# Attention's probabilities turned by products with a diagonal of reciprocals, ahead of the outputs of the pair before

### What does this kernel compute?

```python
def block_attention(q, k, v):
    ...
    scale = d ** -0.5
    def one_block(qi):
        s = jnp.einsum('bqhgd,bkhd->bhgqk', qi, k, preferred_element_type=F32) * scale
        p = jax.nn.softmax(s, -1).astype(v.dtype)
        return jnp.einsum('bhgqk,bkhd->bqhgd', p, v)
...
att_l = block_attention(q_l, jnp.concatenate([k_l, k_c], 1), jnp.concatenate([v_l, v_c], 1))
...
    att_c = block_attention(q_c, k_c, v_c)      # only where with_ctx_out, that is in the first layer
```

### What does the change do?

The probabilities are not scaled any more. VectorE scales the identity by the reciprocals of the sums instead, into one of two buffers of 128 columns, and waits before it for the turn that read the buffer two units earlier. TensorE turns the raw exponentials with an ordinary product whose weights are the probabilities and whose moving operand is that diagonal, in place of a transpose with the identity. And this turning of pair i-1 stands ahead of the outputs of pair i-2 in TensorE's order.

```diff
@@ pe_attention, in pass i
                 if i == 1:
                     pe_readout(pe, layer)
+                if 1 <= i <= n:
+                    for x in (2 * i - 2, 2 * i - 1):
+                        pe.wait_ge(at_p, base + x + 1)
+                        if x >= 2:
+                            pe.wait_ge(at_pt, base + x - 1)
+                        for s in range(units[x][3] // P):
+                            mm = pe.matmul(ps[:, 6 + x % 2, s * P:(s + 1) * P], probs[x % 4][:, s * P:(s + 1) * P], at_diag[x % 2],
+                                           start=True, stop=True)
+                        mm.then_inc(at_t, 1)
                 if i >= 2:
                     p = i - 2
...
                             if s == nk // P - 1:
                                 mm.then_inc(at_o, 1)
-                if 1 <= i <= n:
-                    for x in (2 * i - 2, 2 * i - 1):
-                        pe.wait_ge(at_p, base + x + 1)
-                        if x >= 2:
-                            pe.wait_ge(at_pt, base + x - 1)
-                        for s in range(units[x][3] // P):
-                            mm = pe.transpose(ps[:, 6 + x % 2, s * P:(s + 1) * P], probs[x % 4][:, s * P:(s + 1) * P], K("ident"))
-                        mm.then_inc(at_t, 1)
@@ dve_attention, for unit x
                     link(dve.reciprocal(at_small[:, 3, x:x + 1], at_small[:, 2, x:x + 1]))
-                    pr = probs[x % 4][:, 0:units[x][3]]
-                    dve.tensor_scalar(pr, pr, at_small[:, 3, x:x + 1], None, ALU.mult).then_inc(at_p, 1)
+                    if x >= 2:
+                        dve.wait_ge(at_t, base + x - 1)
+                    dve.tensor_scalar(at_diag[x % 2], K("ident"), at_small[:, 3, x:x + 1], None, ALU.mult).then_inc(at_p, 1)
@@ buffers
+        at_diag = [proj[:, MK, b * P:(b + 1) * P] for b in range(2)]
```

### Where does the old version spend its time?

One profiled execution on the slowest core, in us unless ns is written; L12 is line 12 of the kernel. 1 busy time (PEld: TensorE's weight loads), 2 busy tenths in 40 slices (PEclk: granted clock), 3 DMA queues, 4 the chain that ended last, 5 costly groups with the idle time before them and its releaser, 6 DMA issues.

```text
span 2007.7 us, 34066 instructions
## 1 busy us (share of the span) xinstructions
PE 1865.1 (93%) x14848; PEld 1632.5 (81%) x14848; DVE 1134.5 (57%) x1692; ACT 757.2 (38%) x1054; POOL 307.7 (15%) x270
## 2 busy tenths in 40 slices
PE   6999888999999979988999999999998999889998
PEld 3777555877888768857999999989987777789997
DVE  2644565554353338566555576556765666566654
ACT  3432563221122225355333443343454333344332
POOL 1011001999080010100000100002001111000000
PEclk8999999999999988898999999999999999999999
DMA  8154112565353222203555555544340111255552
GB/s 339 64 191 183 68 43 84 182 211 173 121 186 123 85 74 72 76 22 105 185 177 184 200 189 177 176 144 165 128 158 23 44 44 44 77 173 174 188 173 80
DMA packets 39605, 266.20 MB, mean 133 GB/s; under 512 B 4384, under 2 KB 4512, under 8 KB 11168
## 3 DMA queue, kind: packets, MB, share of 16 engines
q1 hardware_dynamic: 34560, 244.10, 35.2%
q0 software_dynamic: 4608, 16.78, 2.7%
q10 hardware_dynamic: 288, 3.15, 0.4%
HBM read 262.96 MB, written 1.05 MB: 131 GB/s over the span
## 4 chain that ended last, share of the span: by engine, by line
PE 78%; DVE 9%; POOL 5%; ACT 5%; issue 2%; DMA 1%; SPq 0%; ACTq 0%; DVEq 0%; POOLq 0%
PE ps L600 19%; PE ps L601 18%; PE ps L602 18%; PE ps L2751 3%; POOL work L1015 2%; DVE W L580 2%; PE ps L926 1%; PE ps L606 1%; PE ps L1555 1%; POOL work L1016 1%; PE ps L608 1%; PE ps L607 1%; PE ps L1342 1%; DMA ring<-w_ada_dram 1%; PE ps L2297 1%
## 5 line engine op out<-in xcount | busy, mean ns | idle before, releaser
L580 DVE TENSOR_TENSOR W<-ring,W 128x2048 fp32r<-128x2048 f32 (+2 forms) x194 | 439.5, 2267 | 260.6 <-ACT W L571 260.3
L571 ACT ACTIVATE W<-ring 128x2048 fp32r<-128x2048 f32 (+2 forms) x194 | 359.0, 1853 | 136.0 <-PE ps L602 129.0
L600 PE MATMUL ps<-h_lat,W 128*128 128x256 f32 x1056 | 301.9, 286 | 4.0 <-DVE h_lat L747 4.0
L601 PE MATMUL ps<-h_lat,W 128*128 128x256 f32 x1056 | 300.0, 284 | 0.0
L602 PE MATMUL ps<-h_lat,W 128*128 128x256 f32 x1056 | 299.9, 284 | 0.0
L600 PEld LDWEIGHTS ps<-h_lat,W 128*128 128x128 f32 x1056 | 203.6, 193 | 5.5 <-issue 4.6
L601 PEld LDWEIGHTS ps<-h_lat,W 128*128 128x128 f32 x1056 | 204.0, 193 | 0.3 <-issue 0.2
L602 PEld LDWEIGHTS ps<-h_lat,W 128*128 128x128 f32 x1056 | 203.9, 193 | 0.0
L699 POOL TENSOR_TENSOR work<-work 128x512 f32<-128x512 f32 (+1 forms) x48 | 48.7, 1014 | 997.4 <-ACT work L681 806.9
L600 PE MATMUL ps<-hidden_lat,W 128*128 128x256 f32 x528 | 150.4, 285 | 6.3 <-DVE hidden_lat L912 6.3
L601 PE MATMUL ps<-hidden_lat,W 128*128 128x256 f32 x528 | 150.2, 284 | 0.0
(11 more groups left out here) (387 smaller groups left out, 4207.0 us busy)
## 6 DMA issues: line engine op xcount, KB each, us to landing
ring<-w_up_dram SPq DMA_DIRECT2D x88, 1024.0 KB, 5.0
ring<-w_down_dram SPq DMA_DIRECT2D x43, 1024.0 KB, 4.9
ring<-w_ada_dram SPq DMA_DIRECT2D x32, 1024.0 KB, 6.0
work<-w_ada_dram POOLq DMA_DIRECT2D x32, 512.0 KB, 4.3
ring<-w_rkv_dram SPq DMA_DIRECT2D x13, 1024.0 KB, 5.0
ring<-w_fm_dram SPq DMA_DIRECT2D x10, 1024.0 KB, 4.9
ring<-w_out_dram SPq DMA_DIRECT2D x8, 1024.0 KB, 4.9
ring<-w_gates_dram SPq DMA_DIRECT2D x8, 1024.0 KB, 4.9
```

The source lines that it names most:

```text
L571: act.activation(slots[SLOT[s]][:, 0, 0:cols], ring[:, u % RING, 0:cols], ACT.Copy).then_inc(w_high, 1)
L580: dve.tensor_tensor(slots[SLOT[s]][:, 1, 0:cols], ring[:, u % RING, 0:cols], slots[SLOT[s]][:, 0, 0:cols], ALU.subtract).then_inc(w_low, 1)
L600: pe.matmul(o, slots[SLOT[s]][:, 0, at:at + cols], high, start=first, stop=False)
L601: pe.matmul(o, slots[SLOT[s]][:, 0, at:at + cols], low, start=False, stop=False)
```

### How fast was the old version?

| | before |
|---|---|
| device time, median of 3 runs (lowest to highest) | 2010.8 us (2003.0 to 2010.97) |
| profiled execution: its own time; span of the core | 2009.54 us; 2007.7 us |
| busy in the span: PE, DVE, ACT, POOL | 1865.1, 1134.5, 757.2, 307.7 us |
| mean granted TensorE clock | 0.968 |
| attention of the first layer, 225.60 to 285.48 us | 59.88 us: PE busy 43.18, DVE 47.53, ACT 42.30 us |
| attention of the second layer, 881.00 to 916.21 us | 35.21 us: PE busy 24.57, DVE 24.84, ACT 24.00 us |
| scaling of one unit (L1402), 48 in all | 352 ns at least, 486 ns median, 489 ns at most |

### What did the forecast say?

Attention passes were taken as bound by VectorE's answer, then turn and outputs: 10.1 + 4.5 = 14.6 us, plus 0.5 per stretch, less about 4, taken as +11 us. Predicted 2021.5 us, range 2012 to 2028.

### Faster or slower?

The kernel needs nearly the same time, 0.29% more.

The changed kernel takes 2015.99 us, median of 20 runs (2011.81 to 2020.68), against 2010.32 us of 20 runs before (2003.0 to 2015.17). The ratio is 1.0029, with a 95% interval of 1.0020 to 1.0037: slower by 0.29%, 5.7 us. The profiled execution has a span of 2014.0 us against 2007.7, and a mean granted TensorE clock of 0.969 against 0.968.

A forecast was written before the change was run, and what follows sets the result against it.

The forecast's parts named there:

- forecast 4.63: Pass on 512 keys: 2.56 us scores to transposes, 1.05 second unit's turn, 1.02 outputs; 0.84 us more than before.
- forecast 3.05: Pass on 256 keys: 1.90 us scores to transposes, less 0.07, plus 0.6 turn and 0.6 outputs; 0.56 us more.
- two loops tied: 512-key pass, 3.79 us: outputs wait for ScalarE's copies of earlier transposes; transposes wait for VectorE, 2.76 us after scores.
- What VectorE gave back: VectorE's scaling in a 512-key pass: 0.20 us returned, a diagonal taking 0.28 against 0.486.
- passes behind a weight split: One attention pass in each of the two stretches stands behind a weight split and adds 0.5 us each.
- starts and ends: Both attention stretches' starts and tails, where the turn no longer stands behind outputs, give back about 4 us.

### Why was the prediction right, and why the loss was half of its sum?

The prediction said slower, 2021.5 us in a range of 2012 to 2028; the kernel took 2015.99 us, 0.29% more than before (1.0020 to 1.0037). The main cause was as forecast: the outputs, moved behind a turn that waits for VectorE, lengthened a pass on 512 keys from 3.79 to 4.66 us and the attention by 10.66 us. The rest of the kernel, for which the forecast put down nothing, took 4.4 us less.

**The cause: the outputs left VectorE's shadow.** In each pass TensorE issues the scores of one pair of units (a unit is 128 queries of one head), and VectorE can finish the second unit of the pair before only after the maximum of those scores. Before, the outputs ran in that time. In the changed kernel they come behind the turn that waits for VectorE, and a pass on 512 keys went from 3.79 to 4.66 us (forecast 4.63), one on 256 keys from 2.49 to 3.08 us (forecast 3.05, where its terms add up to 3.03). The two attention stretches grew by 10.66 us (forecast 11). That it is the place of the outputs was shown with the same instructions in another order: with the outputs between the turns of the two units, the passes were 4.26 and 2.50 us and the stretches took 8.30 us less than in the changed kernel. The order alone, with the old transposes, made the passes 4.36 and 2.88 us. The forecast's premise that two loops tied was right as well: in that run the second unit's transposes began 2.75 us after the scores, at a wait for VectorE, and in the old kernel 2.76 us after them without one.

**The second cause: the product is dearer than the transpose.** A turn of 512 columns holds TensorE for about 1.09 us (256.56 to 257.64 after) where the transposes held it 0.59 us (261.24 to 261.83 with the old transposes moved forward): two records for each 128x128 block against one. The Trainium skill's page "Perfetto Trace Analysis", section "Transposes", says to use the transpose for a transposition and not an ordinary matmul; the trace agrees, by these two numbers. When the outputs stand in the shadow again, 2.36 us of the growth remain: the passes on 512 keys, where TensorE has no wait left, add 3.8 us by this price, those on 256 keys are back at 2.50 us and add nothing, and the ends of the stretches give back 1.6. In the old order, where the outputs wait for ScalarE's copies of the turned probabilities, the product alone added 8.55 us to the stretches, so putting the old order back would have regained only 2.1 of the 10.66. The costs of order (6.98 us alone) and product (8.55 alone) do not add up: each lengthens a different loop of the pass, and the longest counts. In the changed kernel that is VectorE's.

**What VectorE gave back bought little.** The diagonal is 286 ns against 486 for the scaling, 0.20 us a unit on 512 keys, as forecast. It shortens the chain, and the 4.66 us already hold it.

**The terms of the sum that were mis-sized.** The forecast took 12 passes on 512 keys at 0.84 us and 8 on 256 at 0.56, 14.6 us, one more for passes behind a weight split, and 4 off for starts and ends. That makes 11.6, which it took as 11. Measured by the starts of the scores, from the third pass on the passes on 512 keys added 8.5 us in both layers, those behind the splits included, and those on 256 keys 3.5; the starts added 1.1 where they were to give back, and the ends gave back 2.5 (6.23 against 7.70 us in the first layer, 9.34 against 10.37 in the second). Of the starts' 1.1 us, 0.9 go with the clock: just there, from 225.4 to 228.8 us, the changed kernel's profile was granted 0.50 and the old one 1.00, and two other profiles with the diagonal, at 1.00 there, started 0.9 us faster. Passes that cost 3.5 us less than forecast and starts and ends that gave back 2.6 us less nearly cancel, 10.7 against 11: that the sum came out so close is luck.

**The step that failed: nothing was put down for the rest of the program.** The forecast's sum holds the attention alone. Outside the attention the program took 1899.9 us against 1904.3 in the profiled executions, and this took back 4.4 of the 10.66 us. Half of that can be seen in one place: the projection behind the first layer's attention began with products 0.43 us apart before and 0.23 us apart after, that is at the lower of TensorE's two clocks (1.2 GHz, granted 0.50 for 4.9 us) and at the higher (2.4 GHz), and took 46.32 and 44.07 us. Before, TensorE had waited 1.24, 0.84 and 0.69 us ahead of the last products of the attention and the first of the projection; with unread transposes put into such waits of the old kernel the projection took 44.07 us there too. Another 1.6 us lie between this projection and the second layer's attention (542.08 against 543.72 us, with 47.8 us at the lower level against 51.2). In all, the trace's record of the clock gives 112.6 us at the lower level outside the two stretches against 121.4 before: 8.8 us less, and the rest of the span is shorter by half of that. In the other kernels too, rest of the span and time at the lower level go together in the table below, to about 2 us. Over whole runs, the time at the lower level, as 2 x (1 - mean clock) x span, was 120.1 us on average in 20 runs of the changed kernel against 130.5 us in 33 runs of the old one. Among those 33 runs of the same program the time goes with it, from 2002.1 us at a mean clock of 0.972 to 2018.9 at 0.964, about 0.43 us for each us at the lower level. 10.4 us less are then worth some 4.5 (an estimate), and 10.7 - 4.5 = 6.2 us, against 5.7 measured.

| kernel | pass on 512, 256 keys | both stretches | rest of the span | lower level in that rest | mean clock over its runs | time |
|---|---|---|---|---|---|---|
| before | 3.79, 2.49 | 103.4 us | 1904.3 us | 121.4 us | 0.9675 | 2011.0 us |
| changed | 4.66, 3.08 | 114.1 | 1899.9 | 112.6 | 0.9702 | 2016.0 |
| old transposes, new order | 4.36, 2.88 | 110.4 | 1905.8 | 124.1 | 0.9659 | 2018.0 |
| diagonal, old order | 4.28, 2.76 | 112.0 | 1900.7 | 112.7 | 0.9677 | 2016.1 |
| diagonal, outputs between the turns | 4.26, 2.50 | 105.8 | 1903.9 | 116.1 | 0.9677 | 2012.6 |
| old kernel with idle products | 3.78, 2.49 | 103.5 | 1901.6 | 113.2 | 0.9683 | 2006.3 |

(Passes, stretches, rest and lower level are of the profiled executions, time and clock of 10 to 33 runs. The changed kernel's runs were not taken beside those of the four others.)

The stretches hold some of the clock as well: 10.2 us of them were at the lower level in the changed kernel, 8.8 before, 16.9 with the old transposes in the new order and 6.8 with the outputs between the turns. The passes, all read at the higher level, compare the kernels more cleanly than the stretches do.

**What stays open.** Why the changed kernel's mean clock over its runs is the highest of the six. A busier TensorE in the attention is not enough of a reason: with the diagonal in the old order, or the outputs between the turns, the projection also began at full clock (44.07 us in both), yet the mean clock over the runs was 0.9677, hardly more than before. Nor do the waits ahead of the projection tell by their length at which level it begins: with the old transposes in the new order TensorE waited 0.85, 0.38 and 0.73 us and it began at the lower level, with the diagonal in the old order 1.02, 0.61 and 0.70 us and it began at the higher. So the unread transposes are shown to go with the full clock in one profile; that a mere shift in time would have done the same is not excluded. At that clock the run with the outputs between the turns came to only 3.4 us less than the changed kernel, where its stretches were 8.3 us shorter, and the two intervals of the whole time overlap. That the order is the main cause rests on the passes and stretches in the traces, not on the whole times.

### What carries over to other kernels?

When two loops of a pipelined pass tie, taking an engine's work out of one of them helps only if it is not put into the other: write down for each wait what the engine does meanwhile, and keep there a piece that depends on nothing of this pass. To turn a tile and scale it in one product costs the dearer product on TensorE; see first whether TensorE has room for it (here on 256 keys, not on 512). And a forecast of a few tenths of a per cent for a program whose granted clock changes from run to run should take the clock's part from several runs, since a local gain or loss of 5 us can be hidden by it.

### What did the runs show of the hardware?

Four float32 products of 128x128 occupy TensorE for 1.09 us here, four transposes for 0.59: the transposing form leaves one record a block, the ordinary product two. With transposes whose results nobody reads put into waits of 0.6 to 1.2 us, the products that follow started at the full clock in the one profile taken (granted 1.00 instead of 0.50; 44.07 against 46.32 us for the same projection). And the time of one and the same program moved with its granted clock by 0.8% over 33 runs, from 2002.1 us at 0.972 to 2018.9 at 0.964, more than the change did.
